# Gate and up products of both feed-forward blocks by Strassen's method: seven block products in place of eight

## The diff under test

In the gate and up products of 20 of the 22 hidden tiles of each block, the pair of tiles is treated as a 2x2 block product: the two halves of the model width (four slices of 128) by gate and up on the weight side, two halves of the tokens (524 each) on the other. Seven products of a combined weight quarter with a combined activation quarter take the place of eight. The combinations of activations are made once for each block. Those of weights are made by VectorE for each pair (`sums`, four operations of 512 columns). The seven products go into three pairs of PSUM banks; ScalarE and VectorE move and add them (`V1`, `V2`, `G1`, `G2`, five additions) before SiLU and gating. GpSimd splits weight quarters of 512 columns instead of whole tiles of 1,024, into a ring of six places that the down weights share. A product is issued as two column groups of 262 in place of chunks of 352, 352 and 344. The first two hidden tiles of a block are made as before, the second of them with its chunks in another order. Some constants that attention and the mixer need are made later, and small tensors have moved in memory.

```diff
+        def ring(k):
+
+            p = (k + 2) % 6
+            if p < 4:
+                return [t[:, p // 2, p % 2 * 512:p % 2 * 512 + 512] for t in (whi, wlo)]
+            return [t[:, (p - 4) * 512:(p - 3) * 512] for t in (ring_hi, ring_lo)]
+
+        PAIR_RING = [(0, 1, 2, 3, 4, 5, 0), (5, 0, 1, 2, 3, 4, 5)]
+        DOWN_RING = (1, 2, 3, 4)
+
+        def quadrant(t, kh, th):
+
+            return t[:, 4 * kh:4 * kh + 4, th * HT:(th + 1) * HT]
+
...
+                  (quadrant(hhi, 0, 1), quadrant(hlo, 0, 1)), (comb[4], comb[5]),
+                  (quadrant(hhi, 1, 1), quadrant(hlo, 1, 1))]
+        PBANK = [0, 2, 0, 2, 4, 2, 4]
+        COMB_COUNT = {1: 1, 3: 2, 4: 4, 5: 4}
+
+        def halves(t):
+
+            return t.rearrange("p (a b) -> p a b", b=HC2)
+
+            return set6[:, b:b + 2, 0:HC2]
+        G1, G2 = sg[:, 0:HT], sg[:, HT:T]
+        V1, V2 = hidf[:, 0:HT], hidf[:, HT:T]
+
...
+        def quarter(pool, count, k, src):
+
+            hi, lo = ring(k)
+            pool.tensor_tensor(hi.rearrange("p (k n) -> p k n", n=P), src.rearrange("p (k n) -> p k n", n=P),
+                               ones[:, :].unsqueeze(1).to_broadcast([P, 4, P]), ALU.mult).then_inc(quarter_step, 1)
+            pool.wait_ge(quarter_step, count * 2 + 1)
+            pool.tensor_tensor(lo, src, hi.bitcast(F32), ALU.subtract).then_inc(quarter_step, 1)
 
...
+            def pair(i, s):
+
+                q, n = quarters_before(f, i, s), pairs_before(f, i, s)
+                first = isinstance(i, int) and i == 0
+                raw = raw_of(f, i, 2 * s)
+                d = i * 24 + 24 * NI * f
+                for k in range(RANK):
+                    if k == 0:
+                        pool.wait_ge(raw_loaded[0], raw)
+                    elif k == 5:
+                        pool.wait_ge(raw_loaded[1], raw)
+                    elif k in (1, 4):
+                        pool.wait_ge(sum_ready, times(n, 4, {1: 2, 4: 4}[k]))
+                    if k == 6:
+                        pool.wait_ge(prod_done, times(n, RANK, 1))
+                    elif s == 0 and first:
+                        pool.wait_ge(gemm_done[0 if k in (2, 3) else 1], 3 * (q0 + (1 if k < 2 else 2)))
+                    elif s == 0:
+                        pool.wait_ge(prod_done, times(n, RANK, k - 5))
+                    elif k < 2:
+                        pool.wait_ge(prod_done, times(n, RANK, k - 1))
+                    else:
+                        pool.wait_ge(down_done, d + (12 if k < 4 else 24))
+                    quarter(pool, q + k, PAIR_RING[s][k], SRC[k])
+
+            def down(i):
+
+                q, n = quarters_before(f, i, 0) + RANK, pairs_before(f, i, 0)
+                raw = raw_of(f, i, 1)
+                for k in range(4):
+                    if k < 2:
+                        pool.wait_ge(raw_loaded[k], raw)
+                    pool.wait_ge(prod_done, times(n, RANK, k + 2))
+                    quarter(pool, q + k, DOWN_RING[k], wraw[:, k % 2, k // 2 * 512:k // 2 * 512 + 512])
+
+            def step(i):
+
+                pair(i, 0)
+                down(i)
+                pair(i, 1)
+            step(0)
+            with pool.Fori(1, N_STEPS - 1) as i:
+                step(i)
...
+        def pe_pair(pe, f, i, s):
+
+            q, n = quarters_before(f, i, s), pairs_before(f, i, s)
+            first = isinstance(i, int) and i == 0 and s == 0
+            q0 = ORD_FFN1 if f == 0 else ORD_FFN2
+            for p in range(RANK):
+                pe.wait_ge(quarter_step, q * 2 + (2 * p + 2))
+                if p == 0:
+                    pe.wait_ge(*((gemm_evac[0], 3 * (q0 + 2)) if first else (gate_step, times(n, 3, -1))))
+                elif p == 1:
+                    pe.wait_ge(*((gemm_evac[1], 3 * (q0 + 2)) if first else (added, times(n, 5, -1))))
+                elif p == 2:
+                    pe.wait_ge(gate_step, times(n, 3, 1))
+                elif p == 3:
+                    pe.wait_ge(added, times(n, 5, 1))
+                elif p == 4 and not first:
+                    pe.wait_ge(added, times(n, 5, 0))
+                elif p == 5:
+                    pe.wait_ge(added, times(n, 5, 2))
+                elif p == 6:
+                    pe.wait_ge(added, times(n, 5, 3))
+                if first and p in COMB_COUNT:
+                    pe.wait_ge(h_ready, NORM0[2 * f] + 3 + COMB_COUNT[p])
+                hi, lo = ring(PAIR_RING[s][p])
+                mh, ml = MOVING[p]
+                new = p in (0, 1, 4)
+                for c in range(2):
+                    cs = slice(c * HC2, (c + 1) * HC2)
+                    for k in range(4):
+                        mm = products(pe, set6[:, PBANK[p] + c, 0:HC2], hi[:, k * P:(k + 1) * P], lo[:, k * P:(k + 1) * P],
+                                      mh[:, k, cs], ml[:, k, cs], new and k == 0, k == 3, True)
+                mm.then_inc(prod_done, 1)
+
...
+            def pair(i, s):
+
+                n = pairs_before(f, i, s)
+                act.wait_ge(prod_done, times(n, RANK, 1))
+                act.wait_ge(hid_ready, i * 4 + (f * (6 + 2 * N_PAIRS) + 6 + 2 * s))
+                act.activation(halves(V1), psum_pair(0), ACT.Identity).then_inc(gate_step, 1)
+                act.wait_ge(prod_done, times(n, RANK, 3))
+                act.activation(halves(G1), psum_pair(0), ACT.Silu).then_inc(gate_step, 1)
+                act.wait_ge(added, times(n, 5, 5))
+                act.activation(G2, G2, ACT.Silu).then_inc(gate_step, 1)
+
...
+            def sums(i, s, part):
+
+                n, q = pairs_before(f, i, s), quarters_before(f, i, s)
+                first = isinstance(i, int) and i == 0 and s == 0
+                if part == 0:
+                    for slot in range(2):
+                        v.wait_ge(raw_loaded[slot], raw_of(f, i, 2 * s))
+                    v.tensor_tensor(RAW21, RAW11, RAW21, ALU.subtract).then_inc(sum_ready, 1)
+                    v.wait_ge(sum_ready, times(n, 4, 1))
+                    if not first:
+                        v.wait_ge(quarter_step, q * 2 - (0 if s == 0 else 8))
+                    v.tensor_tensor(stmp[:, :], RAW22, RAW21, ALU.subtract).then_inc(sum_ready, 1)
+                elif part == 1:
+                    v.wait_ge(sum_ready, times(n, 4, 2))
+                    v.wait_ge(quarter_step, q * 2 + 2)
+                    v.tensor_tensor(RAW11, stmp[:, :], RAW11, ALU.add).then_inc(sum_ready, 1)
+                else:
+                    v.wait_ge(quarter_step, q * 2 + 4)
+                    v.tensor_tensor(stmp[:, :], RAW12, stmp[:, :], ALU.subtract).then_inc(sum_ready, 1)
+
+            def add(i, s, p, dst, bank, other, after):
+
+                n = pairs_before(f, i, s)
+                v.wait_ge(prod_done, times(n, RANK, p + 1))
+                if after is None:
+                    v.wait_ge(gate_step, times(n, 3, 1))
+                else:
+                    v.wait_ge(added, times(n, 5, after))
+                v.tensor_tensor(halves(dst), psum_pair(bank), halves(other), ALU.add).then_inc(added, 1)
...
+            def gated(i, s, h):
+
+                n = pairs_before(f, i, s)
+                if h == 0:
+                    v.wait_ge(gate_step, times(n, 3, 2))
+                    v.wait_ge(added, times(n, 5, 4))
+                    v.tensor_tensor(V1, G1, V1, ALU.mult).then_inc(hid_step, 1)
+                else:
+                    v.wait_ge(gate_step, times(n, 3, 3))
+                    v.tensor_tensor(V2, G2, V2, ALU.mult).then_inc(hid_step, 1)
+
+            def convert(i, s, h):
+
+                n = pairs_before(f, i, s)
+                x, hs = (V1, V2)[h], slice(h * HT, (h + 1) * HT)
+                v.wait_ge(hid_step, i * 8 + (HID_STEPS * f + 14 + GATED_AT[s][h]))
+                v.tensor_copy(hidhi[:, s, hs], x).then_inc(hid_step, 1)
+                v.wait_ge(hid_step, i * 8 + (HID_STEPS * f + 14 + COPIED_AT[s][h]))
+                v.tensor_tensor(hidlo[:, s, hs], x, hidhi[:, s, hs].bitcast(F32), ALU.subtract).then_inc(hid_ready, 1)
+
...
+            def step(i, first=False, last=False):
+
+                if not first:
+                    add_u2(i, 0)
+                add_u3(i, 0)
+                add_c22(i, 0)
+                add_c21(i, 0)
+                gated(i, 0, 0)
+                add_c12(i, 0)
+                for u in range(24):
+                    down_unit(i, u)
+                    if u == 2:
+                        gated(i, 0, 1)
+                    elif u == 6:
+                        sums(i, 1, 0)
+                    elif u == 10:
+                        sums(i, 1, 1)
+                    elif u == 13:
+                        sums(i, 1, 2)
+                convert(i, 0, 0)
+                convert(i, 0, 1)
+                add_u2(i, 1)
+                add_u3(i, 1)
+                add_c22(i, 1)
+                if not last:
+                    sums(i + 1, 0, 0)
+                add_c21(i, 1)
+                gated(i, 1, 0)
```

(247 more changed lines are left out.)

170 lines of the change are left out of this document (92 added, 78 removed).

## What the kernel has to compute

```python
def rmsnorm(x, g):
    xf = x.astype(jnp.float32)
    y = xf * lax.rsqrt(jnp.mean(xf * xf, axis=-1, keepdims=True) + EPS)
    return (y * g.astype(jnp.float32)).astype(x.dtype)

def swiglu(x, g, w_gate, w_up, w_down):
    h = rmsnorm(x, g)
    return (jax.nn.silu(h @ w_gate) * (h @ w_up)) @ w_down

    x = x + 0.5 * swiglu(x, g_ffn1, w_ffn1_gate, w_ffn1_up, w_ffn1_down)
    h = rmsnorm(x, g_mix)
...
    x = x + mixed @ w_o
    x = x + 0.5 * swiglu(x, g_ffn2, w_ffn2_gate, w_ffn2_up, w_ffn2_down)
    return x, k, v, ki, ssm_state, conv_state
```

## Where the time went without the edit

| | before |
|---|---|
| median of three runs | 3552.76 us (3551.74 to 3553.42) |
| span of the profiled execution | 3549.3 us |
| TensorE (PE) busy | 3435.3 us, 97% |
| VectorE (DVE) busy | 2034.2 us, 57% |
| GpSimd (POOL) busy | 1544.5 us, 44% |
| ScalarE (ACT) busy | 769.2 us, 22% |
| chain that ended last, PE's share | 90% |

### Its profile

How to read it: one execution, slowest core, us unless ns; L and a number is a source line. 1 busy time by engine, 2 the same in 40 slices (tenths; PEclk the granted TensorE clock), 3 DMA queues, 4 the chain that set the end, 5 groups by cost and what they waited for, 6 DMA issues and landing times.

```text
span 3549.3 us, 57348 instructions
## 1 busy us (share of the span) xinstructions
PE 3435.3 (97%) x22690; PEld 3251.5 (92%) x22690; DVE 2034.2 (57%) x3072; ACT 769.2 (22%) x1585; POOL 1544.5 (44%) x675
## 2 busy tenths in 40 slices
PE   8999999999899999999889899999999999999998
PEld 7999999998898899999767757889999999999998
DVE  5333334345677999998676646976382533334334
ACT  2000000003232211233566425762100200000000
POOL 3533443342334344444367415974443333443451
PEclk9999999999999999999899997999999999999999
DMA  2111111112212222232223327944251111111111
GB/s 92 54 47 35 47 53 41 41 53 73 57 37 79 81 94 91 82 95 94 60 89 94 90 75 202 244 109 134 70 187 42 51 45 35 50 56 35 41 59 54
DMA packets 392987, 272.45 MB, mean 77 GB/s; under 512 B 54970, under 2 KB 368650, under 8 KB 392856
## 3 DMA queue, kind: packets, MB, share of 16 engines
q1 hardware_dynamic: 373032, 225.76, 22.4%
q10 hardware_dynamic: 19824, 44.95, 3.4%
HBM read 211.05 MB, written 59.81 MB: 76 GB/s over the span
## 4 chain that ended last, share of the span: by engine, by line
PE 90%; DVE 3%; issue 2%; POOL 2%; ACT 2%; DMA 1%; SPq 1%; PEldq 0%; ACTq 0%; DVEq 0%; POOLq 0%; PEld 0%
PE setB L370 10%; PE setA L370 10%; PE setB L371 10%; PE setB L372 10%; PE setA L371 10%; PE setA L372 10%; PE bankC L370 2%; PE bankC L372 2%; PE bankD L370 2%; PE bankD L372 2%; PE bankC L371 2%; PE bankD L371 2%; PE setB L522 1%; PE bankD L2165 1%; PE bankC L1540 1%
## 5 line engine op out<-in xcount | busy, mean ns | idle before, releaser
L350 POOL TENSOR_TENSOR whi<-wraw,ones 128x1024 fp32r<-128x1024 f32 x190 | 466.6, 2456 | 1603.1 <-PE setA L372 1022.4
L370 PE MATMUL setA<-hhi,whi 128*128 128x352 f32 (+1 forms) x2304 | 751.2, 326 | 19.9 <-POOL wlo L353 8.4
L370 PE MATMUL setB<-hhi,whi 128*128 128x352 f32 (+1 forms) x2304 | 748.2, 325 | 1.2 <-POOL wlo L353 1.2
L371 PE MATMUL setA<-hlo,whi 128*128 128x352 f32 (+1 forms) x2304 | 744.2, 323 | 0.0
L372 PE MATMUL setA<-hhi,wlo 128*128 128x352 f32 (+1 forms) x2304 | 743.6, 323 | 0.0
L371 PE MATMUL setB<-hlo,whi 128*128 128x352 f32 (+1 forms) x2304 | 742.3, 322 | 0.0
L372 PE MATMUL setB<-hhi,wlo 128*128 128x352 f32 (+1 forms) x2304 | 741.3, 322 | 0.0
L353 POOL TENSOR_TENSOR wlo<-wraw,whi 128x1024 fp32r<-128x1024 f32 x190 | 480.7, 2530 | 14.9
L370 PEld LDWEIGHTS setA<-hhi,whi 128*128 128x128 f32 x2304 | 435.0, 189 | 33.8 <-issue 17.3
L370 PEld LDWEIGHTS setB<-hhi,whi 128*128 128x128 f32 x2304 | 433.4, 188 | 10.1 <-ACT spill L1012 6.5
L371 PEld LDWEIGHTS setA<-hlo,whi 128*128 128x128 f32 x2304 | 435.1, 189 | 1.7
(11 more groups left out here) (427 smaller groups left out, 5701.5 us busy)
## 6 DMA issues: line engine op xcount, KB each, us to landing
wraw<-in_w_in SPq DMA_DIRECT2D x64, 512.0 KB, 3.7
wraw<-in_w_ffn_gate SPq DMA_DIRECT2D x44, 512.0 KB, 3.8
wraw<-in_w_ffn_up SPq DMA_DIRECT2D x44, 512.0 KB, 3.8
wraw<-in_w_ffn_down SPq DMA_DIRECT2D x44, 512.0 KB, 3.4
abc<-acsD SPq DMA_DIRECT2D x8, 2048.0 KB, 10.7
xcD<-cv ACTq DMA_DIRECT2D x24, 520.0 KB, 2.7
zD<-spill ACTq DMA_DIRECT2D x16, 524.0 KB, 2.7
sraw<-sD SPq DMA_DIRECT2D x2, 4192.0 KB, 13.7
```

The lines of the kernel that those rows point to most:

```text
L350: pool.tensor_tensor(dst_cols(slot, hi), dst_cols(slot), ones[:, :].unsqueeze(1).to_broadcast([P, KD, P]), ALU.mult).then_inc(w_hi, 1)
L370: pe.matmul(out, w1, r1, start=start, stop=False)
L371: pe.matmul(out, w1, r2, start=False, stop=False)
```

## A guess before measuring

The prediction took TensorE, busy for all of 400 us, to bound the kernel where the change acts. It summed 3552.8 - 91 + 130 + 8 = 3600 us and said a little less: 3595 us, range 3490 to 3690.

## Timing with the edit

The kernel now needs 3.9% more time.

The kernel took 3690.68 us (median of four runs, 3688.96 to 3691.75) against 3552.95 us before: ratio 1.0389, 95% interval 1.0375 to 1.0404. The change costs 138 us. The profiled execution's span is 3686.9 us.

The account below looks back on a forecast made before the run.

Parts of the forecast that it names:

- the turns: In the loop, VectorE's SBUF-only operations and GpSimd's splits hinder each other: a subtraction took 2.62 us, alone 0.53.
- the late copy: Before a pair's third product, ScalarE frees the wanted bank late by 2 to 5 us, twice a step at worst.
- the heads of the blocks: At the start of both blocks, the combinations of activations add about 8 us.
- The gain on TensorE: Gate and up pairs: 22.95 us falls to 20.7 at 123 ns a matmul, some 91 us gained over 40 pairs.
- The waits in the loop: Steps of two pairs: TensorE loses 6.5 us a step to added work, 130 us over 20 steps.
- the sums and gating between down units: Between down units, with slack of 0.43 us a unit, four inserts cost TensorE about 2 to 4 us a step.
- The strongest way to the other side: In the loop, VectorE and GpSimd mostly miss each other: about 2 us lost a step, 3510 us; chance of faster 0.37.

## Afterwards

### Why the prediction had the right side and the wrong size

The prediction said slower, 3595 us with 3490 to 3690 as its range. It came out at 3690.68, just above the range, and the loss was 138 us where 42 was forecast. The mechanism that it named, the turns and the late copy, was there, with about the forecast sum of waits. Two terms of its sum failed: it had none for what a wait does to TensorE's clock, and 8 us for the heads of the blocks, which cost 45.7.

**Main cause.** VectorE's operations that touch only SBUF took turns with GpSimd's weight splits, so that VectorE finished converting the hidden tiles of the pair before too late; ScalarE's copy of the first of a pair's seven products waited for that, and TensorE's third product for the copy, 5.8 us a step and 114.0 us in all. With GpSimd's splits cut to an eighth of their columns (the short splits), and the order and all waits as they were, the kernel took 3511.34 us in place of 3690.68. The Trainium skill's page "SBUF — State Buffer", section "SBUF: two separate sides", calls the port pair that the two engines share an exclusive lock held for a whole instruction, wanted by VectorE when it has two SBUF inputs or runs in a mode that uses two ports. The trace agrees: a subtraction of two SBUF tensors was 1667 ns long beside GpSimd and 706 ns almost without it, a cast 1375 and 461, while additions with one input in PSUM kept their 704 ns beside it.

**The gain on TensorE: right.** 123 ns for a matmul of 262 columns was estimated. With the short splits a step of two pairs took 64.9 us, with 0.6 us of waits; less 22.95 us for the down product, the 336 matmuls of its two pairs took 123 ns each. The forecast gain of 91 us over 40 pairs was there to be had.

**The waits in the loop: right in sum, wrong in the parts.** 6.5 us a step were forecast and 6.4 measured. The late copy took 5.8 us in two waits (2 to 5 once or twice was said), and the sums and gating between down units 0.6 us (2 to 4 was said). That the sum fits is luck in part, since one part was too small and the other too large. The sums stand where VectorE has slack, and GpSimd idles until they are made (75.1 of 400 us), so that the two seldom meet there.

**The clock: left out.** No term stood for what a wait does to TensorE's clock. After an idle stretch of 4.75 us its matmuls ran 0.22 us apart in place of 0.12 for 2.5 us. A step took 73.6 us (the mean distance of ScalarE's copies over eight steps) with 6.4 us of waits, so 67.2 us of work, where the same work took 64.3 us with the short splits: 2.9 us a step, some 58 us over 20 steps. About 2 us of the 2.9 are seen as matmuls at the lower level, some 19 a step that started 0.22 us apart in place of 0.12; the rest was not traced. With dummy matmuls in the longer wait the clock stayed up and 23 us came back, although the copy was as late as before and TensorE waited longer elsewhere. The Trainium skill's page "TensorE: Matmul & The Clock Gate", section "What's actually happening", says that 1.2 GHz is the default and that activity releases the throttle; the traces agree.

**The heads of the blocks: sized far too small.** 8 us were forecast for the combinations of activations. Up to the first down unit the blocks lost 25.0 and 20.7 us. The combinations of 2,096 columns are long on VectorE, 2.3 to 6.8 us each, and stand in its list ahead of the casts of the first two hidden tiles that free the banks of PSUM. TensorE waited 4.6 and 14.3 us for two such casts in the first block, and 5.8 and 14.6 us in the second. The turns with GpSimd are a part of it: with the short splits the first down addition came 7.5 us earlier in the first block. The forecast gave no working for its 8 us, and had no term for what stands behind long operations in a list. That moving the casts ahead would give these waits back was not tested.

Put together, the heads cost 25.0 + 20.7 = 45.7 us, the saving in their own matmuls already taken off. A step between them takes 73.6 us where it took 68.9 before (from the down additions at 114.00 and 320.79 us, three steps), so 18 such steps cost 84 us. That is 130 of the 138 us. Of the rest, 3.3 and 2.1 us lie in the two blocks behind the start of their tenth down product, and 2.3 us between the first block's end and the second's first gating. Against the forecast, 38 us more at the heads and 58 us more in the matmuls of the loop come to the 96 us that it was short by, since the gain and the sum of the waits came out about as forecast.

**The strongest way to the other side** was that the turns mostly miss each other, with 3510 us. They did not miss. When the turns were all but taken away, 3511.34 us was measured, close to this price, but by luck in part: a step had 0.6 us of waits and not 2, and the head of the first block was still 17.5 us later than before (131.47 to 114.00).

**A false dependence hid in the wait.** The copy waited for a counter that stood for two conversions, of which only the first reads what the copy overwrites. Waiting for that one alone gave 3586.42 us, 104 us less, and a step of 68.0 us, below the 68.9 us of the kernel before, though VectorE and GpSimd took turns as before. The prediction named the wait but did not ask whether all of it was needed.

### What to carry to other kernels

When work moves to VectorE beside a busy GpSimd, count separately its operations with two SBUF inputs or casts from SBUF to SBUF, and price each with up to the length of one GpSimd operation on top (here 0.9 to 1.0 us beside splits of 1.3 us); the additions that read PSUM went at their own length here. Check that a wait on a shared counter covers only the readers of the buffer that is to be overwritten. Before long operations are put into an engine's list, look for the short one behind them that another engine waits for, and check the engine that a wait is put down to by the end times of the others. Price an idle stretch of TensorE of several microseconds at more than its length, since here the next 12 to 22 matmuls ran at half speed.

### What the runs showed that was not expected

The same wait of 4.75 us was followed by 12 matmuls at the lower clock level in one step and by 22 in the next, so it cost about 1.3 and 2.3 us besides. Filling it with matmuls of no use made the kernel 23 us faster, although they did no part of its work.
